# Gate and bookkeeping work placed behind the first gather, last activation kept in an idle buffer, place table two slabs earlier

## The chip, the cores and the metric

The kernel runs on one core of one Trainium2 chip. The metric is the device time of one execution in microseconds (us), median of the runs. All arithmetic is float32; the large matmuls take each float32 operand as a pair of fp32r tensors, a high part and the remainder ("low"), and add three products (high times high, low times high, high times low).

## The reference, cut to what matters

One layer of a hybrid encoder on 512 tokens of 1024 columns: norm, projection, retention and differential attention, output projection, residual add. Behind it comes the stage that this case is about:

```python
h2 = rms_norm(x, norm2_w[l])
x = x + moe_ffn(h2, ...)

logits = ht @ w_router + b_router
top_val, top_idx = lax.top_k(logits, TOP_K)           # 4 of 32 experts for each token
gates = jax.nn.softmax(top_val, axis=-1)
def expert_block(args):
    xb, e = args
    u = xb @ w1[e] + b1[e]
    glu = jnp.minimum(u[:, :D_FF], SWIGLU_LIMIT)
    lin = jnp.clip(u[:, D_FF:], -SWIGLU_LIMIT, SWIGLU_LIMIT)
    act = glu * jax.nn.sigmoid(SWIGLU_ALPHA * glu) * (lin + 1.0)
    return act @ w2[e] + b2[e]
```

Each expert's rows are weighted by their gate and summed into their tokens.

## The kernel before

Each engine has its program written out by hand; semaphores order the engines among each other, and on one engine the order is that of the code. A busy stretch of about 360 us computes everything up to the router. Then the experts run.

**Passes and slabs.** The weights stream from memory in slabs of 1 MB, [128, 2048] float32: eight "up" slabs (w1) and four "down" slabs (w2) for each of 32 experts, 384 in all, through a ring of 12 places. SyncE issues the loads and waits for `slab_used` before it fills a place again. For each slab ScalarE copies the high part (`w_high`, L587, four buffers), VectorE subtracts to get the low part (`w_low`, L979, three buffers), and TensorE runs 12 matmuls of 512 columns (`up` or `down`): four with the token block's high part, four with its low part, four with the low weights. Pass p has the up slabs of expert p (s = 0 to 7) and then the down slabs of expert p-1 (s = 8 to 11); pass 0 has only up slabs, pass 32 only the four down slabs of expert 31. PSUM banks 0 to 3 take the up results, 4 and 5 the down results, 6 and 7 the transposes and, in bank 6, the place table.

**The token block.** At most 96 places are kept for an expert. `hot` (VectorE, L960) builds a one-hot matrix, `index` (TensorE, L1287) multiplies it with the table `tokens` of three columns (token number, token number minus 512, gate), and `places` (VectorE, L967 to L972) turns the result into `place_idx`, `place_row` and the gates `gate_at`. With `place_idx` GpSimd fetches the rows (`fetch`, L414), TensorE transposes them (`turn_rows`, L1294), ScalarE and VectorE write the pair `ht_hi`, `ht_lo`. Behind the up slabs ScalarE evacuates PSUM (`u_out`, L599), VectorE clamps, ScalarE applies silu (`gate`), VectorE multiplies (`act_row`), TensorE transposes the result (`turn_act`, L1300), and ScalarE and VectorE split it into `act_hi` and `act_lo`. `y_out` (ScalarE, L623) scales the down result by the gates, and GpSimd adds the rows to `sums` in memory (`put`, L421). GpSimd's order in pass p is put(p-2), then fetch(p+1).

**Order around the start of the experts.** VectorE computes the gates (L940 to L948), then ranks and places (L951, L954), hot(0), places(0), two `w_low`, the list of experts with more than 96 tokens ("overflow bookkeeping", L954 to L1031), then adds eight gate biases to X (L1035). TensorE runs index(0), transposes the gates (L1354), and computes the eight gate biases, gates times b2 (L1347), in four banks, so that the fifth waits for the first L1035. Only then come turn_rows(0) and the first slab; the wait on `b1lo_ready` stands there too. SyncE writes X as the start of `sums`, block by block after the biases, before the load of slab 12.

**Order in a pass.** VectorE calls places(p+1) behind w_low of s = 4 (s = 2 in pass 0). TensorE calls index(p+1) behind slab 0, turn_act(p-1) behind slab 2 (behind a wait on `idx_ready`, since both use bank 6) and turn_rows(p+1) behind slab 6. In pass 32 turn_act(31) stands ahead of the first slab, and the first down matmul waits for `actlo_ready` and for y_out(30) (`y_ready`).

Of the kernel before, what the change touches and what calls it, by code (L numbers as in the profile page):

```python
# [16 lines left out]
P = 128  # L17
D = 1024
# [27 lines left out]
PLACES = 4  # L46
DIST = 896
# [45 lines left out]
def build_layer(nc, x, w_in, w_out, w_router, w1, b1r, w2, b2, par, pos, n2r, h2_rows, sums, out):  # L93
# [5 lines left out]
    with ctx:  # L99
# [52 lines left out]
        act_hi, act_lo = sb("act_hi", [P, KD, CAP], f32r), sb("act_lo", [P, KD, CAP], f32r)  # L152
# [48 lines left out]
        def over(name, base, at, n, dt=f32r):  # L201
# [4 lines left out]
        gatesT = arena[:, 6144:6144 + T]  # L206
        b2_sb = arena[:, 6656:6656 + D]
# [13 lines left out]
        sel = over("sel", "HT", 3456, CAP)  # L221

# [10 lines left out]
        par_in, pos_in, wr_in, b_in = sem("par_in"), sem("pos_in"), sem("wr_in"), sem("b_in")  # L233
# [26 lines left out]
        pads, n2_in, b1hi_ready, b1lo_ready, eye_ready = (sem(n) for n in (  # L260
            "pads", "n2_in", "b1hi_ready", "b1lo_ready", "eye_ready"))
# [119 lines left out]
        def _(pool):  # L381
# [15 lines left out]
            pool.wait_ge(yv_done, NB * HEADS)  # L397
            pool.wait_ge(consts, 5)
            nc.gpsimd.memset(gatesT, 0.0).then_inc(pads, 1)
            pool.wait_ge(pads, 1)  # L400
            nc.gpsimd.memset(b2_sb, 0.0).then_inc(pads, 1)
            pool.wait_ge(pads, 2)
# [45 lines left out]
        def _(act):  # L448
# [131 lines left out]
            h2T_out(NB - 1)  # L580

# [31 lines left out]
            def act_high(n):  # L613

                act.wait_ge(actT_done, n + 1)
                nc.scalar.activation(act_hi[:, :, :].rearrange("p (s k) t -> p s (k t)", s=2), ps[:, 6:8, CAP:5 * CAP], ACT.Copy
                                     ).then_inc(acthi_ready, 1)

            def y_out(n, q):

                if n:
                    act.wait_ge(y_stored, 16 * n)
                nc.scalar.activation(yrows, ps[0:CAP, 4:6, :], ACT.Copy, scale=gate_at[0:CAP, q:q + 1]).then_inc(y_ready, 1)  # L623
# [9 lines left out]
            act.wait_ge(b_in, 32)  # L633
# [4 lines left out]
            act.wait_ge(bias_done, 2 * NB)  # L638

            for p in range(NE + 1):  # L640
                for s in range(slabs_of(p)):
# [12 lines left out]
                    if p == 1 and s == 4 or 2 <= p < NE and s == 1 or p == NE and s == 0:  # L654
# [4 lines left out]
                    if p == 1 and s == 8 or 2 <= p < NE and s == 6 or p == NE and s == 1:  # L659
                        act_high(p - 1)  # L660
            act.wait_ge(slab_used, last_down(NE - 1))
            y_out(NE - 1, (NE - 1) % PLACES)

            def over_pass(n, e, at):
                for s in range(SLABS):
# [6 lines left out]
                    if s == 10:  # L672
# [5 lines left out]
                        act_high(n)  # L678
# [8 lines left out]
        def _(v):  # L687
# [251 lines left out]
            for k in range(TOPK):  # L939
                ins = TT(gated[:, k, :].rearrange("p (b e) -> p b e", b=NB),  # L940
                         chose[:, k, :].rearrange("p (b e) -> p b e", b=NB),
                         gate4[:, :, k:k + 1].to_broadcast([P, NB, NE]), ALU.mult)
            link(ins)
            link(TT(pairs, gated[:, 0:2, :], gated[:, 2:4, :], ALU.add))
# [504 lines left out]
```

## Time and profile before

| | |
|---|---|
| median of 3 runs | 1592.98 us (1592.95 to 1593.62) |
| profiled execution, its own time | 1590.51 us |
| its span, first to last instruction | 1588.6 us |
| mean granted TensorE clock | 0.985 |
| TensorE busy | 96% |
| VectorE, ScalarE, GpSimd busy | 75%, 63%, 16% |
| weight load, issue to landing, median | 6.6 us |

The profile is of one execution. In a row of the timeline the first number is the start and the second the busy time of the group; in brackets stands how long the engine was idle before it and what ended that. Matmul ends are modelled and overlap the next start, so that a slab is best read from start to start. Line numbers are those of the kernel before.

### The profile page before, as it was taken

The page shows a single profiled execution, that of the slowest core. Times are in us where ns is not written, and L with a number is a line of the kernel's source. Part 1 is how long each engine was busy: PE and PEld are TensorE (multiplying, and loading weights), DVE is VectorE, ACT ScalarE, POOL GpSimd, SP SyncE. Part 2 cuts the span into 40 slices and gives each one's busy share as a digit, 9 for nine tenths or more (in the row PEclk, how much of TensorE's full clock was granted, in tenths as well). Part 3 has the DMA queues.
Part 4 walks back from the last instruction along what each step waited for, and adds up shares of the span by engine and source line. Part 5 has one row for each costly group of instructions (what it writes and reads, how often), then busy time and mean ns, then how long its engine had stood idle before and what let it go on. Part 6 is the DMA issues. An engine that isn't in the chain of part 4 may idle for free.

```text
span 1588.6 us, 17349 instructions
## 1 busy us (share of the span) xinstructions
PE 1524.6 (96%) x6850; PEld 998.5 (63%) x6851; DVE 1195.6 (75%) x1058; ACT 1001.8 (63%) x774; POOL 258.1 (16%) x81
## 2 busy tenths in 40 slices
PE   7999999996999999999999999999999999999994
PEld 3444446554666666666666666666666666666663
DVE  4154366527788888888888888888888888888882
ACT  4123322123777777777777777777777777777772
POOL 0000000001022222222222222222222222222210
PEclk9999999996999999999999999999999999999997
DMA  6221111315999999999999999999999999999962
GB/s 224 99 74 53 53 54 54 129 45 226 351 346 363 376 366 367 364 368 371 356 365 358 364 369 375 365 365 368 365 368 367 356 368 356 364 368 373 370 242 73
DMA packets 91972, 458.19 MB, mean 288 GB/s; under 512 B 8752, under 2 KB 8880, under 8 KB 59056
## 3 DMA queue, kind: packets, MB, share of 16 engines
q1 hardware_dynamic: 82480, 428.24, 71.2%
q0 software_dynamic: 7168, 25.17, 6.3%
q10 hardware_dynamic: 2240, 3.64, 0.6%
q8 instruction: 55, 0.90, 0.2%
q14 instruction: 29, 0.24, 0.0%
HBM read 439.85 MB, written 19.27 MB: 289 GB/s over the span
## 4 chain that ended last, share of the span: by engine, by line
PE 51%; DVE 24%; issue 13%; DMA 6%; ACT 5%; POOL 1%; DVEq 0%; POOLq 0%; ACTq 0%
DVE w_lo L979 16%; PE ps L1113 12%; PE ps L1307 8%; PE ps L1309 8%; PE ps L1312 8%; DMA HT<-h_rows,place_idx 6%; PE ps L1227 3%; ACT w_hi L587 3%; DVE X L999 2%; PE ps L1294 1%; PE ps L1333 1%; PE ps L1300 1%; DVE X L990 1%; DVE X L991 1%; PE ps L1139 1%
## 5 line engine op out<-in xcount | busy, mean ns | idle before, releaser
L979 DVE TENSOR_TENSOR w_lo<-ring,w_hi 128x2048 fp32r<-128x2048 f32 x384 | 870.9, 2287 | 162.8 <-PE ps L1312 112.5
L587 ACT ACTIVATE w_hi<-ring 128x2048 fp32r<-128x2048 f32 x384 | 732.1, 1915 | 226.3 <-PE ps L1312 199.1
L421 POOL DMA_INDIRECT sums<-HT,place_row x32 | 191.7, 5991 | 892.5 <-ACT HT L623 864.8
L1307 PE MATMUL ps<-w_hi,ht_hi 128*96 128x512 f32 x1024 | 283.2, 398 | 4.6 <-DVE b_lo L1038 2.5
L1309 PE MATMUL ps<-w_hi,ht_lo 128*96 128x512 f32 x1024 | 277.3, 392 | 0.0
L1312 PE MATMUL ps<-w_lo,ht_hi 128*96 128x512 f32 x1024 | 276.7, 392 | 0.0
L1309 PEld LDWEIGHTS ps<-w_hi,ht_lo 128*96 128x96 f32 x1024 | 165.5, 162 | 70.4
L1312 PEld LDWEIGHTS ps<-w_lo,ht_hi 128*96 128x96 f32 x1024 | 165.2, 161 | 70.2
L1307 PEld LDWEIGHTS ps<-w_hi,ht_hi 128*96 128x96 f32 x1024 | 158.5, 162 | 62.8 <-issue 5.2
L1318 PE MATMUL ps<-w_hi,act_hi 128*96 128x512 f32 x512 | 143.0, 401 | 5.5 <-issue 5.5
L1113 PE MATMUL ps<-ring,HT 128*128 128x512 f32 x320 | 141.4, 600 | 0.2 <-ACT arena L473 0.2
L1321 PE MATMUL ps<-w_hi,act_lo 128*96 128x512 f32 x512 | 140.3, 396 | 0.0
L1324 PE MATMUL ps<-w_lo,act_hi 128*96 128x512 f32 x512 | 139.6, 394 | 0.0
L1318 PEld LDWEIGHTS ps<-w_hi,act_hi 128*96 128x96 f32 x512 | 80.5, 162 | 49.6 <-issue 17.8
L1113 PEld LDWEIGHTS ps<-ring,HT 128*128 128x128 f32 x320 | 60.5, 192 | 79.2 <-issue 77.7
L1321 PEld LDWEIGHTS ps<-w_hi,act_lo 128*96 128x96 f32 x512 | 83.0, 162 | 36.9
L1324 PEld LDWEIGHTS ps<-w_lo,act_hi 128*96 128x96 f32 x512 | 82.9, 162 | 36.2
L599 ACT ACTIVATE X<-ps 96x2048 f32<-96x2048 f32 x32 | 60.2, 1882 | 46.7 <-PE ps L1333 46.7
L414 POOL DMA_INDIRECT HT<-h_rows,place_idx x32 | 61.7, 1929 | 123.8 <-DVE place_row L972 115.0
L1113 PE MATMUL ps<-HT,ring 128*128 128x512 f32 x128 | 57.1, 599 | 0.0
L1227 PE MATMUL ps<-ring 128*128 128x512 f32 x128 | 55.8, 593 | 0.0
L833 DVE TENSOR_REDUCE small<-ps 128x1 f32<-128x512 f32 x32 | 20.6, 685 | 40.7 <-PE ps L1139 40.6
(210 smaller groups left out, 1031.0 us busy)
## 6 DMA issues: line engine op xcount, KB each, us to landing
ring<-in_w SPq DMA_DIRECT2D x384, 1024.0 KB, 6.6
ring<-in_w_in SPq DMA_DIRECT2D x6, 2048.0 KB, 8.0
ring<-in_w_out SPq DMA_DIRECT2D x2, 2048.0 KB, 7.9
X<-in_x SPq DMA_DIRECT2D x4, 512.0 KB, 6.5
ring<-in_w_in SPq DMA_DIRECT2D x4, 512.0 KB, 9.3
h_rows<-HT ACTq DMA_DIRECT2D x4, 512.0 KB, 2.6
sums<-X SPq DMA_DIRECT2D x4, 512.0 KB, 11.5
out<-sums SPq DMA_DIRECT2D x4, 512.0 KB, 5.7
```

What stands on the lines that cost most here:

```text
L414: nc.gpsimd.indirect_dma_start(hrow, None, h2_rows, bass.IndirectOffsetOnAxis(ap=place_idx[0:CAP, :], axis=0)).then_inc(row_in, 16)
L421: nc.gpsimd.indirect_dma_start(sums, bass.IndirectOffsetOnAxis(ap=place_row[0:CAP, q:q + 1], axis=0), yrows, None, compute_op=ALU.add).the ...
L587: nc.scalar.activation(w_hi[g % HIGHS][:, :], slot_of(g), ACT.Copy).then_inc(whi_ready, 1)
L979: TT(w_lo[g % LOWS][:, :], slot_of(g), w_hi[g % HIGHS][:, :].bitcast(f32), ALU.subtract).then_inc(wlo_ready, 1)
L1113: m = MM(bank(j % 2), lhs, rhs, start=k == 0, stop=k == KD - 1)
L1227: m = MM(bank(w if w < 4 else w % 2), mixT[:, k, b * P:(b + 1) * P], pair(2 + 2 * s)[:, k, :], start=k == 4, stop=k == 3)
L1307: MM(ps[0:CAP, c, :], a_hi, hi[:, c * W:(c + 1) * W], start=k == 0, stop=False)
L1309: MM(ps[0:CAP, c, :], a_lo, hi[:, c * W:(c + 1) * W], start=False, stop=False)
L1312: m = MM(ps[0:CAP, c, :], a_hi, lo[:, c * W:(c + 1) * W], start=False, stop=False)
L1318: MM(ps[0:CAP, 4 + c % 2, :], act_hi[:, 2 * k + c // 2, :], hi[:, c * W:(c + 1) * W], start=k == 0 and c < 2, stop=False)
L1321: MM(ps[0:CAP, 4 + c % 2, :], act_lo[:, 2 * k + c // 2, :], hi[:, c * W:(c + 1) * W], start=False, stop=False)
L1324: m = MM(ps[0:CAP, 4 + c % 2, :], act_hi[:, 2 * k + c // 2, :], lo[:, c * W:(c + 1) * W], start=False, stop=k == DOWNS - 1 and c >= 2)
```

## The change

It reorders the start of the experts, moves two pieces of work inside the passes, and gives the last expert other buffers:

- VectorE takes the ranks first: copy of the counts, rank, places, hot(0), and the gates behind it. The index of expert 0 multiplies two columns only; the gate column is multiplied later by four matmuls of its own (`gate_done`), once the gates are there.
- `gatesT` and `b2_sb` lie on 32 partitions in other memory, so that GpSimd's two memsets go; b2 is loaded behind the stores of h2. A gate bias multiplies 32 rows instead of 128. The biases use six banks: six run ahead of turn_rows(0), the last two behind slabs 2 and 3 of pass 0. VectorE adds four of them, then w_low(0), the low rows, two more biases, b1_lo and w_low(1).
- The overflow bookkeeping goes to passes 2, 3, 4 and 5, each behind w_low of s = 4.
- places(p+1) stands behind w_low of s = 2. turn_act waits for `gates_read`. The first fetched rows are split at s = 7 of pass 0.
- Expert 31: turn_act(31) stands behind slab 10 of pass 31, its pair goes into the idle token buffers `ht_hi`, `ht_lo`, its down slabs use banks 0 and 1, and the wait on `y_ready` is gone there. y_out(30) stands behind the first w_high of pass 32.

```diff
+BIAS_BANK = [0, 1, 2, 3, 4, 5, 4, 5]
...
-            nc.gpsimd.memset(gatesT, 0.0).then_inc(pads, 1)
-            nc.gpsimd.memset(b2_sb, 0.0).then_inc(pads, 1)
...
+            act.wait_ge(h2_stored, 16 * NB)
+            act.dma_start(b2_sb, b2.rearrange("a e d -> (a e) d")).then_inc(b2_in, 16)
...
-                    if p == 1 and s == 1 or 2 <= p + 1 < NE and s == 10:
-                        rows_high(1 if p == 1 and s == 1 else p + 1, (p + (s == 10)) % 2)
-                    if p == 1 and s == 2:
+                    if p + 1 < NE and s == (10 if p else 7):
+                        rows_high(p + 1, (p + 1) % 2)
+                    if p == 1 and s == 1:
                         u_out(0)
...
+                    if p == NE - 1 and s == 11:
+                        gate(NE - 1)
+                        act_high(NE - 1, ht_hi[:, NE % 2, :])
-                    if p >= 2 and s == 3:
+                    if 2 <= p < NE and s == 3 or p == NE and s == 0:
                         act.wait_ge(slab_used, last_down(p - 2))
                         y_out(p - 2, (p - 2) % PLACES)
...
+            v.wait_ge(gate_done, 1)
+            place_gates(0).then_inc(gate_read, 1)
+            for w in range(4):
+                gate_bias(w)
+            w_low(0)
             rows_low(0, 0)
+            gate_bias(4)
+            gate_bias(5)
             v.wait_ge(b1hi_ready, 1)
             TT(b1_lo[:, :], b1_sb, b1_hi[:, :].bitcast(f32), ALU.subtract).then_inc(b1lo_ready, 1)
+            w_low(1)
...
+                    if p == 0 and s in (2, 3):
+                        gate_bias(4 + s)
-                    if p + 1 < NE and s == (4 if p else 2):
+                    if p + 1 < NE and s == 2:
...
                         places(p + 1, (p + 1) % PLACES)
...
+                        place_gates((p + 1) % PLACES).then_inc(gates_read, 1)
...
-                    if 1 <= p < NE and s == 11:
+                    if 1 <= p < NE and s == (11 if p < NE - 1 else 10):
                         clamp(p)
...
+                    if p == 3 and s == 4:
+                        over_keys()
...
+                    elif n == NE - 1:
+                        if k == 0:
+                            pe.wait_ge(actlo_ready, NE)
+                        slab(g, down(k, hi, lo, ht_hi[:, NE % 2, :], ht_lo[:, NE % 2, :], 0), hi, lo)
...
+                    if p == 0 and s in (2, 3):
+                        pe.wait_ge(bias_added, 3 + s)
+                        gate_bias(4 + s)
...
                         if p + 1 < NE:
-                            pe.wait_ge(idx_ready, p + 2)
+                            pe.wait_ge(gates_read, p + 1)
                         turn_act(p - 1)
+                    if p == NE - 1 and s == 10:
+                        pe.wait_ge(actlo_ready, NE - 1)
+                        turn_act(NE - 1)
```

VectorE between the softmax of the gates and the first slab, in the kernel before. L948 fills the gate column of `tokens`, L960 is hot(0), L967 to L972 places(0), L979 w_low, L1035 the gate biases.

```order
L940 TENSOR_TENSOR arena<-arena,small 128x128 x3
L944 TENSOR_TENSOR arena<-arena 128x256 [waits dve_chain]
L945 TENSOR_TENSOR arena<-arena 128x128 [waits dve_chain]
L948 COPY tokens<-arena 128x128 [waits consts,gts_ready]
L951 SCALAR_TENSOR_TENSOR arena<-ps,mask 128x128 [waits rank_done]
L954 TENSOR_SCALAR arena<-arena 128x128 [waits dve_chain]
L960 TENSOR_TENSOR HT<-iota_s,arena 128x384 [waits h2_stored,h2T_done,dve_chain]
L967 CAST place_idx<-ps 96x1 [waits idx_done]
```

The same place in the changed kernel, from the ranks to the second w_low (L952 is hot, L959 to L963 places, L967 the gate column, L1021 a gate bias, L989 w_low, L994 the low rows).

```order
L942 COPY arena<-ps 128x32 [waits rank_done,dve_chain]
L943 SCALAR_TENSOR_TENSOR arena<-ps,mask 128x128
L946 TENSOR_SCALAR arena<-arena 128x128 [waits dve_chain]
L952 TENSOR_TENSOR HT<-iota_s,arena 128x384 [waits h2_stored,h2T_done,dve_chain]
L973 TENSOR_TENSOR arena<-arena,small 128x128 x4
L959 CAST place_idx<-ps 96x1 [waits idx_done]
```

```order
L967 TENSOR_SCALAR small<-ps 96x1 [waits gate_done]
L1021 TENSOR_TENSOR X<-ps,X 128x512 [waits bias_done] x4
L989 TENSOR_TENSOR w_lo_54<-ring,w_hi_50 128x2048 [waits whi_ready]
L994 TENSOR_TENSOR ht_lo<-ps,ht_hi 128x768 [waits hthi_ready]
L1021 TENSOR_TENSOR X<-ps,X 128x512 [waits bias_done] x2
L1056 TENSOR_TENSOR b_lo<-arena,b_hi 128x512 [waits b1hi_ready]
L989 TENSOR_TENSOR w_lo_55<-ring,w_hi_51 128x2048 [waits whi_ready]
L952 TENSOR_TENSOR HT<-iota_s,arena 128x384 [waits idx_done,gT_done]
L989 TENSOR_TENSOR w_lo_56<-ring,w_hi_52 128x2048 [waits whi_ready]
L1021 TENSOR_TENSOR X<-ps,X 128x512 [waits bias_done]
L959 CAST place_idx<-ps 96x1 [waits idx_done]
```

Four gate operations moved from ahead of hot(0) to behind it, the 25 operations of the bookkeeping are gone from here, and hot(1), which TensorE's index(1) needs, now stands behind the second w_low; the seventh bias stands ahead of places(1).

TensorE at the turn from pass 31 to pass 32, in the kernel before (L1324 is the end of slab 11, L1300 turn_act(31), L1318 the first down slab of expert 31).

```order
L1324 MATMUL ps<-w_lo_55,act_hi 96x512 x3
L1300 MATMUL ps<-ident,X 128x96 [waits actrow_ready]
L1300 MATMUL ps<-ident,X 128x96 x7
L1318 MATMUL ps<-w_hi_50,act_hi 96x512 [waits whi_ready,y_ready,actlo_ready]
L1318 MATMUL ps<-w_hi_50,act_hi 96x512 x3
```

And in the changed kernel, from the end of slab 10:

```order
L1361 MATMUL ps<-w_lo_54,act_hi 96x512 x3
L1335 MATMUL ps<-ident,X 128x96 [waits actrow_ready,actlo_ready]
L1335 MATMUL ps<-ident,X 128x96 x7
L1356 MATMUL ps<-w_hi_53,act_hi 96x512 [waits whi_ready]
L1356 MATMUL ps<-w_hi_53,act_hi 96x512 x3
L1358 MATMUL ps<-w_hi_53,act_lo 96x512 x4
L1361 MATMUL ps<-w_lo_55,act_hi 96x512 [waits wlo_ready]
L1361 MATMUL ps<-w_lo_55,act_hi 96x512 x3
L1356 MATMUL ps<-w_hi_50,ht_hi 96x512 [waits whi_ready,actlo_ready]
```

The transpose moved one slab ahead, and the wait for `y_ready` is gone from the first down slab of expert 31.

## Rows read from the trace of the kernel before

**Rows 1.** Section 5 of the page, its first two groups: busy us, mean ns.

```profile
L979 DVE TENSOR_TENSOR w_lo<-ring,w_hi 128x2048 fp32r<-128x2048 f32 x384 | 870.9, 2287 | 162.8 <-PE ps L1312 112.5
L587 ACT ACTIVATE w_hi<-ring 128x2048 fp32r<-128x2048 f32 x384 | 732.1, 1915 | 226.3 <-PE ps L1312 199.1
```

**Rows 2.** Waits of TensorE: line, releaser, us in total, times, longest.

```profile
PE ps L1300 <- DVE place_row L972: 8.3, 29, 0.3
PE ps L1318 <- issue: 5.5, 1, 5.5
...
PE ps L1294 <- DMA HT<-h_rows,place_idx: 3.1, 8, 1.1
```

**Rows 3.** Waits of SyncE's DMA queue, same columns.

```profile
SPq L340 <- PE ps L1312: 694.4, 252, 6.8
```

**Rows 4.** Timeline from the gates to the second expert: start, us, engine, line.

```profile
364.47 0.90 DVE L940 TENSOR_TENSOR arena<-arena,small 128x128 f32<-128x128 f32 x4
...
366.37 0.28 DVE L951 SCALAR_TENSOR_TENSOR arena<-ps,mask 128x128 f32<-128x128 f32 x1
...
367.70 1.41 PE L1287 MATMUL ps<-tokens,HT 128*96 128x3 f32 x8 [3.21 <-DVE HT L960]
...
370.54 5.35 POOL L414 DMA_INDIRECT HT<-h_rows,place_idx  x1 [64.69 <-DVE place_row L972]
...
370.66 6.10 PE L1347 MATMUL ps<-arena 128*128 128x512 f32 x8 [0.68 <-ACT arena L632]
...
373.94 0.96 DVE L954 TENSOR_SCALAR arena<-arena 128x128 f32<-128x128 f32 x5
...
380.00 2.48 DVE L1035 TENSOR_TENSOR X<-ps,X 128x512 f32<-128x512 f32 x4
...
388.47 0.96 DVE L984 TENSOR_TENSOR ht_lo<-ps,ht_hi 128x768 fp32r<-128x768 f32 x1 [0.81 <-ACT ht_hi L592]
...
390.13 1.13 PE L1307 MATMUL ps<-w_hi,ht_hi 128*96 128x512 f32 x4 [2.54 <-DVE b_lo L1038]
...
393.56 1.15 PE L1307 MATMUL ps<-w_hi,ht_hi 128*96 128x512 f32 x4
...
413.79 0.48 PE L1333 MATMUL ps<-b_hi,sel 32*96 32x512 f32 x4
...
416.52 1.99 PE L1307 MATMUL ps<-w_hi,ht_hi 128*96 128x512 f32 x4 [2.02 <-issue]
```

**Rows 5.** TensorE in one microsecond: busy (instructions), granted clock, DMA share, GB/s.

```profile
375.00:376.00 1.00, 1.00 (x3) 0.73 0.00 0
```

**Rows 6.** Timeline of a middle pass.

```profile
715.57 6.31 POOL L421 DMA_INDIRECT sums<-HT,place_row  x1 [28.09 <-ACT HT L623]
...
721.01 0.88 PE L1300 MATMUL ps<-ident,X 96*128 96x96 f32 x8 [0.29 <-DVE place_row L972]
...
722.19 1.79 POOL L414 DMA_INDIRECT HT<-h_rows,place_idx  x1 [0.30 <-issue]
...
732.75 0.82 PE L1294 MATMUL ps<-ident,HT 96*128 96x96 f32 x8
```

**Rows 7.** DMA issues: the 32 fetches (L414); one fetch alone; the 32 puts (L421).

```profile
DMA to landing us min/median/max: 8.2/9.0/11.6
...
HT<-h_rows,place_idx POOLq DMA_INDIRECT x1, 10.9
...
DMA to landing us min/median/max: 5.2/12.8/14.9
```

**Rows 8.** Timeline of the end of pass 31 and of pass 32.

```profile
1541.51 1.88 ACT L599 ACTIVATE X<-ps 96x2048 f32<-96x2048 f32 x1 [1.46 <-PE ps L1333]
...
1552.57 0.82 PE L1300 MATMUL ps<-ident,X 96*128 96x96 f32 x8
...
1558.94 1.99 PE L1318 MATMUL ps<-w_hi,act_hi 128*96 128x512 f32 x4 [5.54 <-issue]
...
1563.80 1.09 PE L1318 MATMUL ps<-w_hi,act_hi 128*96 128x512 f32 x4
```

More of the change, by code:

```diff
@@ L637, in _ @@
             rows_high(0, 0)
-            act.wait_ge(bias_done, 2 * NB)
             for p in range(NE + 1):
@@ L938, in _ @@
             link(TT(gate4, ev, spread(esum, TOPK), ALU.mult))
[L939 to L944, printed above, removed]
-            TT(gts.rearrange("p b e -> p (b e)"), gated[:, 0, :], gated[:, 1, :], ALU.add).then_inc(gts_ready, 1)
-            v.wait_ge(gts_ready, 1)
-            v.wait_ge(consts, 7)
-            nc.vector.tensor_copy(tokens[:, :, :, 2], gts.rearrange("p b e -> p e b")).then_inc(table_ready, 1)
             v.wait_ge(rank_done, 1)
+            nc.vector.tensor_copy(counts, bank(1, NB * NE, NE))
             link(STT(rank, bank(1, 0, NB * NE).rearrange("p (b e) -> p b e", b=NB), 1.0, mask[:, :, :], ALU.add, ALU.mult))
@@ L972, in places, with place_gates @@
                 STT(place_row[0:CAP, q:q + 1], at, float(T), vacant[0:CAP], ALU.add, ALU.add).then_inc(idx_ready, 1)
+            def place_gates(q):
+                return TS(gate_at[0:CAP, q:q + 1], ps[0:CAP, 6, 2:3], 1.0 / ALPHA, None, ALU.mult)
+            v.wait_ge(h2T_done, NB)
+            v.wait_ge(h2_stored, 16 * NB)
+            hot(0, 0)
+            for k in range(TOPK):
+                ins = TT(gated[:, k, :].rearrange("p (b e) -> p b e", b=NB),
+                         chose[:, k, :].rearrange("p (b e) -> p b e", b=NB),
+                         gate4[:, :, k:k + 1].to_broadcast([P, NB, NE]), ALU.mult)
+            places(0, 0)
+            link(ins)
+            link(TT(pairs, gated[:, 0:2, :], gated[:, 2:4, :], ALU.add))
+            TT(gts.rearrange("p b e -> p (b e)"), gated[:, 0, :], gated[:, 1, :], ALU.add).then_inc(gts_ready, 1)
+            v.wait_ge(gts_ready, 1)
+            v.wait_ge(consts, 7)
+            nc.vector.tensor_copy(tokens[:, :, :, 2], gts.rearrange("p b e -> p e b")).then_inc(table_ready, 1)
             def w_low(g):
@@ L1009, in _ @@
-            hot(0, 0)
-            places(0, 0)
-            w_low(0)
-            w_low(1)
-            for c in range(1, MAX_CHUNK):
-                ins = chunk_places(c)
-            link(ins)
-            for c in range(1, MAX_CHUNK):
-                key = over_key[:, c - 1, :]
-                link(TS(key, iota_s[:, 0:NE], 1.0 + NE * c, None, ALU.add))
-                link(STT(key, bank(1, NB * NE, NE), float(CAP * c), key, ALU.is_gt, ALU.mult))
-            keys = over_key.rearrange("p c e -> p (c e)")
@@ new lines, in over_keys, with over_choice @@
+            def over_keys():
+                for c in range(1, MAX_CHUNK):
+                    key = over_key[:, c - 1, :]
+                    link(TS(key, iota_s[:, 0:NE], 1.0 + NE * c, None, ALU.add))
+                    link(STT(key, counts, float(CAP * c), key, ALU.is_gt, ALU.mult))
+            def over_choice():
+                keys = over_key.rearrange("p c e -> p (c e)")
+                for i in range(MAX_OVER // 8):
+                    top = over_top[:, 8 * i:8 * i + 8]
+                    link(nc.vector.max(top, keys))
+                    if i < MAX_OVER // 8 - 1:
+                        link(nc.vector.match_replace(out=keys, in_to_replace=top, in_values=keys, imm_value=0.0))
@@ L1382, in _ @@
                     if first and s == UPS - 1:
+                        if p == 0:
+                            pe.wait_ge(b1lo_ready, 1)
                         up_bias(p)
```

146 lines of the change are left out of this document (78 added, 68 removed).

## The prediction

> **What bounds the kernel now.** I read the waits of TensorE first, then those of the DMA queue that loads the weights, then the timeline at the three places that the change touches. In the expert stage TensorE hardly ever stands still. Its waits there are 29 waits of 0.29 us in front of turn_act (8.3 us), 8 waits of turn_rows for fetched rows (3.1 us) and one of 5.5 us at the last expert [rows 2]. The queue of weight loads waits for TensorE, 694 us in 252 waits at the up slabs alone, so the ring is full and memory bandwidth is not the limit [rows 3]. For each slab VectorE needs 2.29 us and ScalarE 1.92 us [rows 1]. TensorE needs 2.77 us: from the end of the transpose at 721.67 (0.66 us behind 721.01) to 732.75 lie four slabs [rows 6]. So what TensorE loses or gains in this stage is lost or gained in the span. Ahead of it, between 364 and 390, VectorE's chain decides: TensorE starts the first slab at 390.13 after 2.54 us of waiting for VectorE [rows 4].
>
> **The start of the experts, up to the first slab.** The gate operations between 364.47 and 366.37 leave the path to hot(0): 1.9 us, less the added copy of the counts. No row shows that copy; it lies between nothing and the 0.28 us of L951, and I take 0.1 us, since the rank needn't wait for it [rows 4]. So index(0) starts at 365.9, and the fetch at 368.7. It lands 8.2 to 9.0 us later, at 376.9 to 377.7 [rows 7]; nothing on the path needs it sooner, as follows. TensorE then has the transposes of the gates, which can't start before the gates are there (about 368.7, since their 1.9 us run beside the index), about 1 us, and the new four matmuls of the gate column, at most the 1.41 us of a whole index at the low clock. That puts the first gate bias at 371.1, against 370.66 now.
>
> A bias is two matmuls: the eight in the row from 370.66 took 6.1 us, the first of them at 1.2 GHz, 0.86 us each; the granted clock rose to 2.4 GHz at about 375.7, 5.1 us behind the start of that work [rows 4, 5]. In the changed kernel TensorE works without a pause from 368.7, so the clock should rise between 373.8 and 375.7, and the sixth bias ends between 377.6 and 378.6. VectorE follows at 0.62 us for each (2.48 us for four) and has four added at 376.5 to 377.6. Behind these stand w_low(0), 2.29 us, and the low rows, 0.96 us [rows 1, 4]. The transpose of the rows and ScalarE's 0.8 us run beside w_low(0). The first slab starts between 380.0 and 381.2, and I take 380.0: **10.1 us earlier**. What made this up: the 6.1 us of bookkeeping between 373.94 and 380.00 are gone, as are the second set of biases and the wait for it.
>
> **What pass 0 gives back.** (a) hot(1) now stands behind the low rows, two biases (1.24), b1_lo (0.6) and w_low(1): 379.9 + 1.2 + 0.6 + 2.3 + 0.55 = 384.6, while slab 0 ends at 382.8. index(1) stands behind slab 0 in TensorE's program, so everything waits 1.8 us. (b) Two biases of 0.86 us lie between slabs: 1.7 us. (c) VectorE waits for the seventh bias, which is issued behind slab 2. Only then come its add, places(1) (0.5) and w_low(3): 0.15 + 0.62 + 0.5 + 2.3 = 3.6 us, in which TensorE has only the eight matmuls with the high part, 1.85 us. 1.7 us of waiting. (d) The same behind slab 3 with w_low(4) and no places: 3.05 - 1.85 = 1.2 us. Together 6.4 us; the start is left with **3.7 us**.
>
> (e) These pauses, with 1.9 us ahead of slab 0, are of the length at which the clock can go either way: behind 2.54 us idle the slab at 390.13 ran at 2.4 GHz (3.43 us to the next slab, index included), behind 2.02 us the one at 416.52 ran its first matmuls at half the clock [rows 4]. Behind the 5.54 us of the last expert a slab took 4.86 instead of 2.77 us, 2.1 us more [rows 8]. A fall in slab 0 would vanish in the 1.8 us of (a). I count one of the other three, at 1.7 us, since part lies in VectorE's shadow. That leaves **2.0 us** of gain, between -1.4 (all three) and 3.7 (none).
>
> A gate bias now contracts 32 rows instead of 128. Four matmuls on 32 rows took 0.48 us together, against 1.13 us for four on 128 rows [rows 4], so one could think it cheaper; but those four sit on four different groups of rows and can run together, while all gate biases sit on the first 32. The value above is that of no saving, the other end is a rival below. The Trainium skill, TensorE: Matmul & The Clock Gate, section "Why this matters for your kernels", says that a single matmul with K = 32 takes as long as with K = 128 and that the gain comes from tiles running at once; by it the gate biases save nothing.
>
> SyncE now issues the last block of `sums` and load 12 behind the eighth add, near 398, instead of 393. Four slabs are used by then, load 12 is wanted only behind slab 8 near 415, and the ring holds the eight slabs before it: nothing. GpSimd's memsets and the b2 load lie ahead of 364 in idle time: nothing.
>
> **The passes.** The 29 waits in front of turn_act go if VectorE reads bank 6 earlier. With places(p+1) behind w_low of s = 2 this is over some 4 us before slab 2 ends, and index(p+1), behind slab 0, is ready by then. That is 8.3 us. But the fetch does not come earlier: GpSimd starts it when the put is through (715.57 + 6.31, fetch at 722.19) [rows 6]. It lands 9.0 us later at the median, at 731.2, 1.5 us ahead of turn_rows at 732.75; one that takes 10.9 us comes 0.3 us late [rows 6, 7]. turn_rows is reached 0.29 us earlier in each pass, so the 8 waits grow by 0.29 us each, and I allow 0.3 us for landings just short of a wait: 2.6 us. What is late next is thus the fetch. Gain **5.7 us**, between 0 and 8.3. The bookkeeping's 25 operations, 6.1 us in all, are spread over four passes, at most some 2.4 us in one. VectorE is behind the low part of slab 4 there and its next work is wanted two slabs later; its idle time ahead of w_low is 162.8 us in the span, some 5 us a pass [rows 1]. I take 0; without that cover it would cost up to 6.1 us.
>
> **The last expert.** Now TensorE idles 5.54 us behind turn_act(31), for ScalarE's and VectorE's split and then for y_out(30), and runs the next slab at the low clock, 2.1 us more [rows 8]. In the changed kernel the transpose comes behind slab 10. Its input is ready: u_out ends at 1543.4 [rows 8], clamp (0.7), w_high of slab 11, silu (1.1), w_low of slab 11 and act_row (1.2) end near 1548.7, a microsecond before slab 10 does. The split (0.8 + 1.0) lies beside slab 11. ScalarE then makes the first high part (1.9), y_out(30) (1.1) and the second, so that the low parts of slabs 12 and 13 come 0.5 and 0.2 us late. Gain 5.5 + 2.1 - 0.7 = **6.9 us**. What the split hides behind is slab 11; without it, it would cost 1.8 us.
>
> **Sum.** 2.0 + 5.7 + 6.9 = 14.6 us. The profiled execution took 1590.5 us and would take 1575.9. The median of the runs lies 2.5 us above it, so the forecast is 1578.4 us.
>
> **Rivals.**
> 1. The fetch takes all. If the earlier weight loads make every fetch land 10.9 us after its issue, 29 waits of 0.6 us cost 17.4 us against 3.1 now, and the gain is 2.0 + 6.9 + 8.3 - 14.3 = 2.9 us: 1590.1. Above 11.1 us for each landing the kernel is slower than before by more than 0.2%; at 11.3 us (29 waits of 1.0 us) it takes 1601.7 us. For it: the longest of now is 11.6 us. Against: the median is 9.0 [rows 7], and the load on memory rises by under 1%. 5% and 4%.
> 2. The clock falls in all three pauses of pass 0: gain 11.2 us, 1581.8. 10%.
> 3. y_out(31) must wait for put(30), which shares its buffer. It is issued about 1.9 us behind the start of slab 12, and y_out(31) comes 11.8 us behind it. A put lands 5.2 us after issue at the quiet end, 12.8 us under the weight loads [rows 7]. The first is early by 4.7 us, the second late by 2.9 us: 1581.3. The loads are over by then, which speaks against it. 9%.
> 4. The change does not do what it says: VectorE gets to places(p+1) late, and turn_act still waits for it. Gain 8.9 us: 1584.1. Against: at the old place, two w_low later, it was late by only 0.29 us. 8%.
> 5. No fall of the clock, and landings that leave turn_rows alone: 3.7 + 8.3 + 6.9 = 18.9 us, 1574.1. 14%.
> 6. A bias of 32 rows at half the price: 0.9 us in pass 0, 2 us ahead of it, 1575.4. 5%.
>
> **How the numbers follow.** The forecast has 45%. All but the first rival end faster by over 0.2% (3.2 us, about what a measurement of this kernel can tell from no change): 91%. The first at 10.9 us is within 0.2%: 5%; beyond 11.1 us slower: 4%. The range from 1572 to 1585 takes in cases 2 to 6 and the bounds of each term, and leaves out the first.
>
> **What would show it.** First slab at 380 to 381; waits ahead of index(1) near 1.8 us and within slabs 3 and 4 (1.7 and 1.2 us); pass 1 at 413 to 415 instead of 416.52; turn_act without a wait, and more than 3.1 us, near 5.7, in front of turn_rows; no idle time ahead of the last expert. Wrong would be a first slab behind 383, waits for the low weights in passes 2 to 5, or landings above 10 us at the median.

## The result, and the profile after

The changed kernel takes 1568.28 us (median of 4 runs, 1567.44 to 1569.35) against 1592.97 us before (4 runs, 1591.72 to 1593.62): a ratio of 0.9853, 95% interval 0.9838 to 0.9868. The forecast was 1578.4 us and the range began at 1572; the change gains 24.7 us where 14.6 were forecast. The profiled execution took 1567.44 us, with a span of 1565.7 us (1588.6 before); it was the fastest of the four, 0.8 us below their median. Medians of different sets of runs should be compared with care: the kernel before has 1592.97 us in this set and 1590.02 and 1593.38 in the two sets of the experiments, where its single runs lie between 1587.4 and 1599.8. The ratios below are to its runs in the same set.

The page of the changed kernel, the group of VectorE's w_low, to be held against [rows 1]:

```profile
L989 DVE TENSOR_TENSOR w_lo<-ring,w_hi 128x2048 fp32r<-128x2048 f32 x384 | 869.7, 2285 | 129.0 <-PE ps L1347 82.2
```

A slab costs VectorE what it did (2.29 us); it only waits less for TensorE. The waits of TensorE in the changed kernel (line, releaser, us in total, times, longest), against [rows 2]:

```profile
PE ps L1347 <- DVE w_lo L989: 2.3, 2, 1.3
...
PE ps L1329 <- DMA HT<-h_rows,place_idx: 1.0, 1, 1.0
```

The 29 waits of turn_act and the 5.5 us of the last expert are gone, as forecast. The fetched rows (L1329 is turn_rows) are waited for once, 1.0 us, where the forecast had 5.7 us in all.

Two landmarks split the span, and the 22.9 us gained in it, into three stretches: the first matmul of pass 1 and the first slab behind the last b_lo row (slab 8 of pass 31, where expert 31's up slabs are over).

| stretch | before, us | changed, us | gain | forecast |
|---|---|---|---|---|
| up to pass 1 | 416.52 | 418.29 | -1.8 | +2.0 |
| pass 1 to slab 8 of pass 31 | 1124.86 | 1107.09 | +17.8 | +5.7 |
| from there to the end | 47.22 | 40.32 | +6.9 | +6.9 |

**The start.** TensorE's timeline in the changed kernel (start, us, line; L1381 are the gate biases, L1342, L1344 and L1347 the three parts of an up slab):

```profile
370.42 10.60 PE L1381 MATMUL ps<-HT 32*128 32x512 f32 x12
380.95 1.54 PE L1329 MATMUL ps<-ident,HT 96*128 96x96 f32 x8
384.43 1.99 PE L1342 MATMUL ps<-w_hi,ht_hi 128*96 128x512 f32 x4 [1.94 <-issue]
...
389.51 0.76 PE L1322 MATMUL ps<-tokens,HT 128*96 128x3 f32 x8
390.13 1.15 PE L1342 MATMUL ps<-w_hi,ht_hi 128*96 128x512 f32 x4
...
400.32 1.16 PE L1347 MATMUL ps<-w_lo,ht_hi 128*96 128x512 f32 x4 [1.34 <-DVE w_lo L989]
...
405.52 1.16 PE L1347 MATMUL ps<-w_lo,ht_hi 128*96 128x512 f32 x4 [0.96 <-DVE w_lo L989]
...
418.29 1.13 PE L1342 MATMUL ps<-w_hi,ht_hi 128*96 128x512 f32 x4 [2.02 <-issue]
```

and the granted clock over the same time (window, busy and instructions, clock, DMA share, GB/s):

```profile
364.00:389.00 25.00, 20.36 (x60) 0.50 0.63 232
389.00:390.00 1.00, 1.00 (x9) 0.82 0.83 340
390.00:418.00 28.00, 23.97 (x108) 1.00 0.55 200
```

The clock stays at 1.2 GHz (0.50) for these 25 us. The twelve matmuls of the six biases take 0.88 us each throughout, the transposes 1.54 instead of 0.82 us, and slab 0 with its index 5.70 us (384.43 to 390.13) instead of 3.43 [rows 4].

**A middle pass.** All engines in the changed kernel, the counterpart of [rows 6] (L419 is the put, L959 to L967 places(p+1), L989 w_low, L412 the fetch, L1335 turn_act):

```profile
711.03 2.28 DVE L989 TENSOR_TENSOR w_lo<-ring,w_hi 128x2048 fp32r<-128x2048 f32 x1
...
712.72 1.91 POOL L419 DMA_INDIRECT sums<-HT,place_row  x1 [29.80 <-ACT HT L621]
...
713.48 0.15 DVE L963 SCALAR_TENSOR_TENSOR place_row<-ps,small 96x1 uint32<-96x1 f32 x1
...
713.62 6.68 DVE L989 TENSOR_TENSOR w_lo<-ring,w_hi 128x2048 fp32r<-128x2048 f32 x3
...
714.93 3.98 POOL L412 DMA_INDIRECT HT<-h_rows,place_idx  x1 [0.30 <-issue]
714.94 1.08 PE L1342 MATMUL ps<-w_hi,ht_hi 128*96 128x512 f32 x4
...
717.71 0.82 PE L1335 MATMUL ps<-ident,X 96*128 96x96 f32 x8
```

Two things differ beyond the wait that is gone. The put takes GpSimd 1.91 us instead of 6.31, and so the fetch, which stands behind it, is issued 6.2 us behind the start of the pass (708.72) instead of 10.6 us. It lands later after its issue (puts, then fetches, min, median and max):

```profile
DMA to landing us min/median/max: 5.2/7.4/13.3
...
DMA to landing us min/median/max: 4.4/12.0/15.5
```

yet 6.2 + 12.0 = 18.2 us behind the pass start is 1.4 us earlier than 10.6 + 9.0 = 19.6. The same stretch of the kernel before, VectorE and GpSimd, shows what VectorE did during the slow put:

```profile
713.88 6.68 DVE L979 TENSOR_TENSOR w_lo<-ring,w_hi 128x2048 fp32r<-128x2048 f32 x3
...
720.80 0.15 DVE L972 SCALAR_TENSOR_TENSOR place_row<-ps,small 96x1 uint32<-96x1 f32 x1
...
720.88 2.29 DVE L979 TENSOR_TENSOR w_lo<-ring,w_hi 128x2048 fp32r<-128x2048 f32 x1
```

The put is issued at 715.57 and ends at 721.88, 1.3 us behind the end of the third of three w_low in a row (720.56), where the small operations of places(p+1) follow. In the changed kernel it ends at 714.63, again 1.3 us behind the end of the w_low ahead of the small operations (713.31), although the next w_low has begun at 713.62. The fetch of [rows 6] ends at 723.98, 0.8 us behind a w_low that ended at 723.17.

**The end.** TensorE's timeline around expert 31 in the changed kernel:

```profile
1533.79 0.82 PE L1335 MATMUL ps<-ident,X 96*128 96x96 f32 x8
...
1537.41 1.14 PE L1356 MATMUL ps<-w_hi,ht_hi 128*96 128x512 f32 x4
...
1539.64 1.16 PE L1361 MATMUL ps<-w_lo,ht_hi 128*96 128x512 f32 x4 [0.17 <-DVE w_lo L989]
```

The transpose stands behind slab 10, slab 12 follows slab 11 without idle time and at full clock; 0.17 us ahead of one low part is all that is left of 5.54 us and a slab at half the clock [rows 8].

### The profile page after: what moved, and what is told of

It reads as the page before. It is cut to its first block, busy times and chain, and to the rows that moved or that the text cites. A ratio compares the mean times of both kernels' runs of the same rounds, so it can differ in the third digit from the quotient of the medians.

```text
span 1565.7 us, 17367 instructions
## 1 busy us (share of the span) xinstructions
PE 1520.9 (97%) x6858; PEld 1001.6 (64%) x6859; DVE 1194.4 (76%) x1059; ACT 1001.3 (64%) x774; POOL 191.8 (12%) x79
## 4 chain that ended last, share of the span: by engine, by line
PE 92%; DVE 3%; ACT 1%; DMA 1%; issue 1%; POOL 0%; POOLq 0%; DVEq 0%; ACTq 0%
PE ps L1342 15%; PE ps L1347 15%; PE ps L1344 14%; PE ps L1148 12%; PE ps L1356 8%; PE ps L1361 7%; PE ps L1358 7%; PE ps L1262 4%; PE ps L1329 1%; PE ps L1370 1%; PE ps L1335 1%; PE ps L1322 1%; PE ps L1174 1%; DVE w_lo L989 1%; DMA HT<-h_rows,place_idx 1%
## 5 line engine op out<-in xcount | busy, mean ns | idle before, releaser
L989 DVE TENSOR_TENSOR w_lo<-ring,w_hi 128x2048 fp32r<-128x2048 f32 x384 | 869.7, 2285 | 129.0 <-PE ps L1347 82.2
L1342 PE MATMUL ps<-w_hi,ht_hi 128*96 128x512 f32 x1024 | 283.9, 399 | 4.0 <-issue 4.0
L1347 PE MATMUL ps<-w_lo,ht_hi 128*96 128x512 f32 x1024 | 278.2, 393 | 2.3 <-DVE w_lo L989 2.3
L1344 PE MATMUL ps<-w_hi,ht_lo 128*96 128x512 f32 x1024 | 277.8, 393 | 0.0
L1347 PEld LDWEIGHTS ps<-w_lo,ht_hi 128*96 128x96 f32 x1024 | 165.5, 162 | 73.9 <-DVE w_lo L989 3.2
L1344 PEld LDWEIGHTS ps<-w_hi,ht_lo 128*96 128x96 f32 x1024 | 165.6, 162 | 71.0
L1342 PEld LDWEIGHTS ps<-w_hi,ht_hi 128*96 128x96 f32 x1024 | 158.3, 162 | 63.8 <-issue 6.2
L419 POOL DMA_INDIRECT sums<-HT,place_row x32 | 64.4, 2011 | 935.0 <-ACT HT L621 901.9
L412 POOL DMA_INDIRECT HT<-h_rows,place_idx x32 | 124.3, 3883 | 123.4 <-DVE place_row L963 114.5
L1356 PE MATMUL ps<-w_hi,act_hi 128*96 128x512 f32 x496 | 137.6, 399 | 0.0
L1358 PE MATMUL ps<-w_hi,act_lo 128*96 128x512 f32 x496 | 135.0, 394 | 0.0
L1361 PE MATMUL ps<-w_lo,act_hi 128*96 128x512 f32 x496 | 134.9, 394 | 0.0
L834 DVE TENSOR_REDUCE small<-ps 128x1 f32<-128x512 f32 x32 | 20.6, 685 | 40.6 <-PE ps L1174 40.6
```

Of the source, the lines that this page charges most:

```text
L412: nc.gpsimd.indirect_dma_start(hrow, None, h2_rows, bass.IndirectOffsetOnAxis(ap=place_idx[0:CAP, :], axis=0)).then_inc(row_in, 16)
L419: nc.gpsimd.indirect_dma_start(sums, bass.IndirectOffsetOnAxis(ap=place_row[0:CAP, q:q + 1], axis=0), yrows, None, compute_op=ALU.add).the ...
L989: TT(w_lo[g % LOWS][:, :], slot_of(g), w_hi[g % HIGHS][:, :].bitcast(f32), ALU.subtract).then_inc(wlo_ready, 1)
L1342: MM(ps[0:CAP, c, :], a_hi, hi[:, c * W:(c + 1) * W], start=k == 0, stop=False)
L1344: MM(ps[0:CAP, c, :], a_lo, hi[:, c * W:(c + 1) * W], start=False, stop=False)
L1347: m = MM(ps[0:CAP, c, :], a_hi, lo[:, c * W:(c + 1) * W], start=False, stop=False)
```

## The experiments

**The place table alone.** The kernel before, with only this of the change:

```diff
-                    if p + 1 < NE and s == (4 if p else 2):
+                    if p + 1 < NE and s == 2:
```

> Kernel before with one edit: places(p+1) behind w_low of s = 2 in every pass. In the two traces a middle pass took 36.50 us before and 36.05 us after, and 8 waits of turn_rows became one. Theory A (the place table alone makes the gain of the passes): the period falls to 36.05 us, the waits of turn_act vanish, turn_rows waits at most once or twice, the span falls by 16 to 17 us to about 1572 us. Theory B (part of it came from the thinner start or the spread bookkeeping): at most 8 us (29 waits of 0.29 us), the rest missing. My recorded reading, with the fetch bound to the end of the put, would give 5.7 us.

It takes 1571.79 us (4 runs, 1569.49 to 1573.02), a ratio of 0.9869 (0.9847 to 0.9891); its span is 1571.3 us, 17.3 below the kernel before, and pass 1 to slab 8 of pass 31 takes 1107.26 us. Every pass from 2 to 30 takes 36.11 or 35.99 us in turn, and there is no wait in front of turn_act or for fetched rows. This is theory A: all but 0.2 us of what the middle of the kernel gains comes from this one line. Its timeline of a middle pass, GpSimd's put and fetch:

```profile
711.12 1.92 POOL L421 DMA_INDIRECT sums<-HT,place_row  x1 [32.10 <-ACT HT L623]
...
713.34 1.79 POOL L414 DMA_INDIRECT HT<-h_rows,place_idx  x1 [0.30 <-issue]
```

**Small operations in VectorE's row, the place table left late.** The kernel before, with work that nobody needs:

```diff
+                    if 1 <= p < NE - 1 and s == 2:
+                        for i in range(4):
+                            TS(small[:, 588 + i:589 + i], iota_s[:, i:i + 1], 1.0, None, ALU.mult)
```

> Kernel before with the place table left at s = 4, and four tiny VectorE operations (one column each) put behind w_low of s = 2, where the changed kernel has places. Theory A (VectorE's subtraction with two inputs in SBUF keeps GpSimd from writing its descriptors, and the put gets through in the pause that small operations make): the put falls from 6.3 to about 2 us although place_row is still written at the old time, and lands near 7.5 us behind its issue instead of 12.8; the fetch still starts behind place_row, so the waits of turn_act stay. Theory B (the long row of the put is GpSimd waiting for place_row of the next fetch): the put stays at 6.3 us. Time within 4 us of before in both.

The four operations take 0.33 us together and cut the put from 6.3 to 1.90 us, though place_row is still written at the old place, behind w_low of s = 4:

```profile
713.11 1.90 POOL L421 DMA_INDIRECT sums<-HT,place_row  x1 [28.15 <-ACT HT L623]
...
713.62 0.33 DVE L1051 TENSOR_SCALAR small<-iota_s 128x1 f32<-128x1 f32 x4
713.86 4.49 DVE L979 TENSOR_TENSOR w_lo<-ring,w_hi 128x2048 fp32r<-128x2048 f32 x2
...
719.52 2.23 POOL L414 DMA_INDIRECT HT<-h_rows,place_idx  x1 [4.51 <-issue]
```

GpSimd then stands idle for 4.51 us until the late place table lets it fetch. Puts land 7.2 us after issue at the median, the waits for fetched rows are gone from the list, and every pass takes 36.74 to 36.86 us. In return VectorE is later at the place table, and turn_act waits 29 times 0.53 us:

```profile
PE ps L1303 <- DVE place_row L972: 15.3, 29, 0.5
```

Together 1593.47 us (10 runs), a ratio of 1.002 (1.0008 to 1.0032). So what held the put was VectorE's unbroken row of w_low, and not the place table of the next fetch (theory B). In every run of this document 30 or 31 of the 32 puts end 1.3 us (one 1.4) behind the end of a w_low that isn't followed at once by another. The Trainium skill, SBUF — State Buffer, section "SBUF: two separate sides", tells of a port pair that VectorE and GpSimd share, locked by a VectorE operation with two SBUF inputs against a GpSimd operation that reads SBUF; w_low reads two SBUF buffers and each small operation at most one, and for the puts the trace agrees. By the section "A bandwidth-pool intuition that's wrong (but worth ruling out)" the blocked side stays blocked until about 0.115 us behind VectorE's end; a row shows only when GpSimd is done, 1.3 us (put) or 0.8 us (fetch) behind a w_low, so no run here shows when the block itself ended, nor that the ports are the cause.

**Gate biases on 32 rows in the kernel before.** One run:

```diff
-                    MM(bank((3, 4, 5, 0)[w % 4]), gatesT[:, w // 2 * P:(w // 2 + 1) * P], b2_sb[:, w % 2 * W:(w % 2 + 1) * W],
+                    MM(bank((3, 4, 5, 0)[w % 4]), gatesT[0:NE, w // 2 * P:(w // 2 + 1) * P], b2_sb[0:NE, w % 2 * W:(w % 2 + 1) * W],
```

> Kernel before with the eight gate biases multiplied over 32 rows instead of 128 (same result). Theory A (matmuls on 32 rows do not bring the clock up): the two rises at 375.7 and 385.8 us are gone, each bias takes 1.71 us to its end, and the first slab runs at 1.2 GHz: 2 to 4 us slower at the first slabs. Theory B (chance of the moment): the clock rises as before and nothing changes.

It takes 1594.91 us, with a span of 1593.0, 4.4 above that of the kernel before. The clock, and the two sets of biases:

```profile
364.00:375.00 11.00, 7.11 (x31) 0.50 0.01 1
375.00:396.00 21.00, 15.58 (x30) 0.50 0.81 303
```

```profile
370.69 7.19 PE L1347 MATMUL ps<-arena 32*128 32x512 f32 x8 [0.68 <-ACT arena L632]
...
391.96 1.99 PE L1307 MATMUL ps<-w_hi,ht_hi 128*96 128x512 f32 x4 [2.54 <-DVE b_lo L1038]
```

Eight matmuls on 32 rows take 7.19 us instead of 6.10 [rows 4], and the clock stays at 1.2 GHz through slab 0, to 396 at least. Pass 1 starts at 420.85 instead of 416.52, and these 4.3 us are nearly all of the difference of the spans. It is a single run, and single runs of the kernel before differ by more than that, so the reading rests on the clock and the rows and not on the time.

**Gate biases on 128 rows in the changed kernel.** gatesT and b2_sb get their other 96 partitions back, zeroed by GpSimd ahead of the stage; the cut of the diff that matters (TensorE waits for the zeros with `pads`):

```diff
-        gatesT = HT[0:NE, 3552:3552 + T]
-        b2_sb = HT[0:NE, D:2 * D]
+        gatesT = HT[:, 3552:3552 + T]
+        b2_sb = HT[:, D:2 * D]
...
+            for i, (at, n, to) in enumerate(((NE, NE, gatesT), (2 * NE, 2 * NE, gatesT), (NE, NE, b2_sb), (2 * NE, 2 * NE, b2_sb))):
+                nc.gpsimd.memset(to[at:at + n], 0.0).then_inc(pads, 1)
```

> Changed kernel with gatesT and b2 on 128 partitions again, rows 32 to 127 zeroed by GpSimd ahead of the first fetch. Theory A (the 32 rows keep the clock low in the start): the clock rises some 5 us into the biases, the twelve matmuls take 7 to 8.5 us instead of 10.6, turn_rows(0) 0.65 instead of 1.5, and slab 0 starts 3 to 4 us earlier and runs at 2.4 GHz: 3 to 6 us faster, about 1563 us. Theory B (not the rows but the absence of the pause between two sets of biases): clock and time as in the changed kernel, 1568 us.

1563.33 us (4 runs, 1562.93 to 1563.5), a ratio to the kernel before of 0.982 (0.98 to 0.984), and a span of 1561.8 us, 3.9 below the changed kernel. TensorE's timeline:

```profile
370.58 7.49 PE L1386 MATMUL ps<-HT 128*128 128x512 f32 x12
377.91 0.82 PE L1334 MATMUL ps<-ident,HT 96*128 96x96 f32 x8
380.67 1.19 PE L1347 MATMUL ps<-w_hi,ht_hi 128*96 128x512 f32 x4 [1.94 <-issue]
381.66 1.91 PE L1349 MATMUL ps<-w_hi,ht_lo 128*96 128x512 f32 x4
...
385.79 1.15 PE L1347 MATMUL ps<-w_hi,ht_hi 128*96 128x512 f32 x4
```

With 128 rows the clock rises within the biases, and the first slab starts at 380.67; the prediction had 380.0 to 381.2. Its arithmetic was right for biases that bring the clock up. But the clock fell again within slab 0, behind 1.94 us of idle time, where theory A had it at 2.4 GHz: with its index the slab takes 5.12 us (380.67 to 385.79) and not 3.43. Nearly all of that would have been lost anyway, since index(1) at 385.09 needs hot(1), which VectorE ended at 385.03. Pass 1 starts at 413.56, 4.7 us earlier than in the changed kernel.

**The seventh and eighth bias added later.** The changed kernel with:

```diff
-                    if p == 0 and s in (2, 3):
-                        gate_bias(4 + s)
+                    if p == 0 and s in (5, 6):
+                        gate_bias(1 + s)
```

> The changed kernel, with VectorE's additions of the seventh and eighth gate bias moved in pass 0 from behind w_low of s = 2 and 3 to behind w_low of s = 5 and 6. In the changed kernel TensorE waits 1.34 us in slab 3 and 0.96 us in slab 4, which the prediction put down to w_low(3) and w_low(4) standing behind these additions. Theory A (that is right, and TensorE has no use for the space in the banks before slab 7): both waits vanish, pass 1 starts near 416.0 instead of 418.29, and the run takes 2.3 us less than the changed kernel, near 1566.0. Theory B (the waits are w_low's lateness from earlier in the pass, whatever stands between): the waits stay within 0.3 us and the time is that of the changed kernel, 1568.3. A third way: without the pauses the following pause ahead of pass 1 is longer, since VectorE is late by the sum of its work and not by its order; then the first two waits go and one of 1.5 us or more stands later, time within 1 us of 1568.

Both waits vanish and pass 1 starts at 415.95, 2.3 us earlier. The clock then fell in the first slab of pass 1, which it had not done in the changed kernel:

```profile
415.95 1.13 PE L1342 MATMUL ps<-w_hi,ht_hi 128*96 128x512 f32 x4 [2.02 <-issue]
...
418.28 1.91 PE L1347 MATMUL ps<-w_lo,ht_hi 128*96 128x512 f32 x4
```

At slab 1 of pass 1 the lead is 0.8 us. The profiled run then also had no wait for rows (1.0 us in the changed kernel), and its span is 1563.9, 1.8 below. The median is 1565.23 us (5 runs, 1564.23 to 1565.68), a ratio to the kernel before of 0.9813 (0.9794 to 0.9832).

**Both repairs**, the 128 rows and the later additions, by the two edits above.

> The changed kernel with both repairs of its start: gate biases contracted over 128 rows (24 partitions of numbers and zeros behind them, written by GpSimd ahead of the stage), and the additions of the seventh and eighth bias behind w_low of s = 5 and 6. Theory A (the two costs are separate): the first slab near 380.7, no waits in slabs 3 and 4 (1.51 and 1.13 us with 128 rows and the old order), pass 1 at 411 to 412, 2.3 to 2.6 us below the 1563.3 of the 128 rows alone: 1560.7 to 1561.0. Theory B (the pauses only move: VectorE's work of pass 0 sets the start of pass 1): pass 1 stays at 413.6 and the time at 1563.3. If the pause ahead of pass 1 makes the clock fall there, 1.6 us of the gain are given back: 1562.5.

(The partitions with numbers are 32 and not 24, one for each expert, and the zeros lie on the other 96.)

1559.19 us (5 runs, 1558.32 to 1562.96), a ratio to the kernel before of 0.9784 (0.9764 to 0.9805): the fastest kernel here, 9 us below the changed one. The clock does not fall at pass 1:

```profile
380.35 1.35 PE L1347 MATMUL ps<-w_hi,ht_hi 128*96 128x512 f32 x4 [1.94 <-issue]
...
410.14 1.13 PE L1347 MATMUL ps<-w_hi,ht_hi 128*96 128x512 f32 x4 [2.02 <-issue]
411.11 1.08 PE L1349 MATMUL ps<-w_hi,ht_lo 128*96 128x512 f32 x4
```

Pass 1 starts 3.4 us ahead of the 128 rows alone (413.56), so the two costs are separate. The spans give 9.1 us together (1556.6 against 1565.7), and 3.9 and 1.8 us for each edit alone. Of the 3.4 us beyond the sum 1.1 lie up to pass 1, 1.1 in the passes and 1.2 at the end. In the passes the run with the later additions alone had lost 1.6 us to the clock in the first slab of pass 1, and the run with the 128 rows alone had waited 1.5 us for rows (0.4 here); the rest was not looked into.

**The place table put back late in the changed kernel.**

```diff
-                    if p + 1 < NE and s == 2:
+                    if p + 1 < NE and s == (4 if p else 2):
```

> The changed kernel with places(p+1) back behind w_low of s = 4 in the passes from 1 on; pass 0 and the last expert stay as changed. Theory A (what the experiment with the place table alone showed: VectorE's place table between two w_low lets GpSimd write the put's descriptors early and takes away the wait of turn_act): the time goes up by 16 to 18 us, to 1584.5 to 1586; puts take 6 us on GpSimd again and turn_act waits 29 times 0.3 us. Theory B (in the changed kernel the gain came from an interplay, the earlier start or the idle token buffer, and the place table alone is worth what the prediction gave it): it goes up by 5.7 us, to 1574.

1588.38 us (9 runs, 1585.65 to 1589.75; 0.9966 of the kernel before, 0.9951 to 0.998). Theory A holds. The two medians, from different sets, are 20.1 us apart and the traces 20.6 us from pass 1 to slab 8 of pass 31 (1127.72 against 1107.09), for the expected 16 to 18; by the two ratios to the kernel before it is 18. TensorE's waits and the put:

```profile
PE ps L1335 <- DVE small L967: 8.4, 29, 0.4
PE ps L1329 <- DMA HT<-h_rows,place_idx: 4.9, 7, 1.5
```

```profile
717.00 6.31 POOL L419 DMA_INDIRECT sums<-HT,place_row  x1 [28.11 <-ACT HT L621]
```

The waits for rows are 4.9 us here against 3.1 in the kernel before, up to 1.5 us long: with a late put they vary from kernel to kernel. One put of this run took 4.12 us (its row, and the two w_low beside it, one by one):

```profile
936.36 4.12 POOL L419 DMA_INDIRECT sums<-HT,place_row  x1 [28.23 <-ACT HT L621]
936.89 2.28 DVE L989 TENSOR_TENSOR w_lo<-ring,w_hi 128x2048 fp32r<-128x2048 f32 x1
939.21 2.29 DVE L989 TENSOR_TENSOR w_lo<-ring,w_hi 128x2048 fp32r<-128x2048 f32 x1
```

It ended at 940.48, 1.3 us behind the second w_low (939.17). The third one began 0.04 us later and not at once, and no small operation stood between them: a short pause in the row is enough for a put.

**The last expert as before, in the changed kernel.** The cut of the diff that matters:

```diff
-                    if p == NE - 1 and s == 10:
-                        pe.wait_ge(actlo_ready, NE - 1)
-                        turn_act(NE - 1)
...
+                if p == NE:
+                    turn_act(NE - 1)
```

> The changed kernel with the last expert as before: clamp, split and transpose of act(31) at the turn of pass 31, and y_out(31) into its old buffer. Theory A (prediction: 5.5 us of idle time and 2.1 us of a half-speed clock, less 0.7): 6.9 us more than the changed kernel, near 1575.2, with an idle time of 5.5 us ahead of the first slab of pass 32. Theory B (clock fall there is not caused by that pause and stays without it, or part of the gain lay elsewhere): 5.5 us more or less, 1573.8.

1574.27 us (4 runs, 1573.9 to 1574.94; 0.9873 of the kernel before, 0.9851 to 0.9895), 6.0 more than the changed kernel by medians of different sets. From slab 8 of pass 31 to the end it takes 47.46 us against 40.32, and idle time and slow slab are back as they were:

```profile
1542.30 1.99 PE L1356 MATMUL ps<-w_hi,act_hi 128*96 128x512 f32 x4 [5.54 <-issue]
```

The span differs by 6.5 us, since pass 1 began 0.75 us earlier in this run (417.54).

## Why the prediction was right in part and wrong in sum

**The last expert: right.** 6.9 us forecast, 6.9 us found between the traces, 6.0 to 7.1 when it is undone. 5.5 us of waiting and 2.1 us of clock went, and rival 3 (y_out(31) behind the put of 30) didn't come: put(30) was issued at 1539.37, and y_out(31) began at 1549.50, right behind the last down matmul (1549.46).

**The passes: direction right, 12 us too small; this is where the forecast failed.** Two terms were wrong, and they make up 11.2 us of the 12.1.

1. "But the fetch does not come earlier: GpSimd starts it when the put is through." The put's 6.31 us were taken as the price of a put. About 1.9 us are enough for one; for the rest w_low kept GpSimd out, as the four small operations show. Moving places(p+1) between two w_low does to the put what they do. The fetch came 4.4 us earlier, and the 5.7 us of waits for rows that were to be "late next" became 1.0. The passes from 2 to 30 took 5.1 us more than 36.50 us each before, and take 1.3 us more than 36.05 us each now; nearly all of it lies in passes with a wait for rows. That is a gain of 3.8 us where the prediction had a loss of 2.6: 6.4 us of the error. The condition of rival 1, and a sign of being wrong, did come: fetches landed 12.0 us after their issue at the median, more than the 10.9 of the rival. It cost nothing, because they were issued 4.4 us earlier. The hints stood in the rows: in [rows 4] a fetch took GpSimd 5.35 us and in [rows 6] one took 1.79, and in [rows 7] the quickest put landed after 5.2 us, less than the 6.31 us that this one spent on GpSimd alone.
2. 8.3 us for 29 waits of 0.29 us. From the start of slab 2 to turn_act lie 3.21 us before (717.80 to 721.01) and 2.77 us in the changed kernel (714.94 to 717.71): a wait of 0.29 us costs 0.44. The list of waits counts only idle time behind the modelled end of a matmul (720.73 here), and that end lies 0.16 us behind the moment at which the next one starts when nothing is waited for (717.80 + 2.77 = 720.57). A pass without a wait for rows took 36.50 us before and takes 36.05 now (36.11 and 35.99 in turn): 0.45 us, 29 times, is 13.1 us, 4.8 more than the forecast.

The last 1.0 us is the clock, which fell in the first slab of pass 1 before and didn't in the changed kernel (from the start of pass 1 to its slab 8 26.58 and 25.61 us). The term of 0 for the bookkeeping nearly held: passes 3, 4 and 5 are as long as the others. In pass 2, though, a fetch took 7.11 us, with five of the moved operations in VectorE's row, and the only wait for rows, of 1.0 us, stands there:

```profile
461.34 7.11 POOL L412 DMA_INDIRECT HT<-h_rows,place_idx  x1 [0.30 <-issue]
...
464.41 1.02 DVE L946 TENSOR_SCALAR arena<-arena 128x128 f32<-128x128 f32 x5
```

The kernel before with the place table alone has neither. No run moved the bookkeeping by itself, so this stays a reading of the traces.

**The start: the wrong sign.** The operations left the path as said (the first bias at 370.42, forecast 371.1), but "the clock should rise between 373.8 and 375.7" missed: with 32 rows it didn't rise until 389, and the first slab came at 384.43, behind the 383 that the prediction had named as a sign of being wrong. The prediction weighed what a bias of 32 rows takes, and took no saving for it, which held (0.88 us at the low clock, forecast 0.86; the two biases between slabs cost 1.05 us each, 2.1 against 1.7); it didn't ask what such matmuls do to the clock. Of 10.1 us at the first slab 5.7 came. (a), the wait of index(1), can't be seen: slab 0 took 2.3 us longer at half clock, and the one-hot rows were there at 388.8. At full clock it would have ended 2.77 us behind its start, at 387.2, and index(1) would have waited 1.6 us, so the slow slab stands in the place of (a), as (e) said of a fall there. (c) and (d) came at 1.34 and 0.96 us, for 1.7 and 1.2, and the run without them shows their cause. Pass 0 gave back 7.5 us (first slab to pass 1 26.39 before, 33.86 now) for the 6.4 of (a) to (d). The sign of (e) stays open: behind the same pause of 2.02 us the first slab of pass 1 ran partly at half clock in the kernel before and in five of the experiments, and at full clock in the changed kernel and in three.

**The sum.** -1.8 + 17.8 + 6.9 = 22.9 us, for 2.0 + 5.7 + 6.9. The error of the passes (+12.1) outweighs that of the start (-3.8), and the fastest case that the prediction had (rival 5, 1574.1) allowed no more than the 8.3 us of listed waits for the passes. Of the 10.1 us between forecast and measured time 8.3 are these; most of the rest is the step from the profiled execution to the median, taken as 2.5 us from the kernel before and 0.8 us in the changed one. No rival had GpSimd's own duration as something that could shrink.

## What to carry over

Before taking an instruction's duration as its price, compare its shortest case: where a GpSimd DMA issue takes 6.3 us in one place and 1.4 to 1.9 in another, look at what VectorE does in the same microseconds, and put VectorE's small operations where they break its row of long ones; then read from the trace whether they let it through, as not all did here. Price a repeated wait from start to start of the work around it and not by its idle time. When matmuls ahead of a stage are made smaller, ask what they do to the clock of the stage behind them.

## What the runs showed that was not expected

- Rows of zeros pay. Twelve bias matmuls with 32 useful rows took 10.60 us on these rows alone, all at 1.2 GHz, and 7.49 us on 128 rows, 96 of them zero, with the clock at 2.4 GHz for the last of them. In the place where the kernel before has them, eight took 7.19 and 6.10 us.
- VectorE work of 0.33 us that computes nothing took 4.4 us off a GpSimd issue. A pause of 0.04 us between the second and the third w_low let one put through as well (4.12 us). Puts and fetches differ: a put waited out three back-to-back w_low (6.31 us), while with the place table moved alone 29 fetches got through between two of them (1.79 us); in the changed kernel most fetches waited out two (3.98 us), and one three (7.11 us), although five operations of one input stood ahead of the third. What makes the difference was not tried.
- A fetch that is issued 4.4 us earlier lands 3.0 us later after its issue (12.0 and 9.0 us at the median). 2.2 us of that are its own longer time on GpSimd (3.98 and 1.79 us); the rest was not looked into.
